# Four squares instead of two to a product with ones, in three RMS norms of a decoder layer

## What was changed

For norms 1, 2 and 3 (tiles 0 to 2 of the last) GpSimd adds four fp32 squares with three additions: two pairs in place, and then both to a bf16 tile. A tile's sum takes two products with ones. The fourth tile of norm 3 is in two halves: the first keeps its pairs (4 products), the second its 8 single squares. Norm 2's squares get four fp32 buffers of their own (sqy). Norm 0 is unchanged. All order tables are new; of them the rows for the ends and the norms are shown.

```diff
@@ -28,45 +28,43 @@
 
 
 ORDER_PE = """
-a8 f4 a f5 a7 f10 a4 f4 a4 f3 a4 f6 a4 f240 b f2 b f2 b f2 b f4 b f6 b3 f5 b3 f b f3 b f2 p f p b2 p2 b p4 s2 v2 q v2
...
-A8 u3 A4 u2 A2 u A4 u A4 u2 A8 B96 w6 c w2 c w2 c w2 c w2 c w3 c w5 c2 w6 c2 w5 c2 w3 c2 g c g c w8 c2 w4 c2 g w2 c
-w2 c2 g w2 c w2 g w6 c2 w2 c2 g c g c g c2 g243 d4 g7 d4 g4 d g5 d g d2 g6 d3 g4 d g2 d8
+a9 f5 a7 f10 a4 f7 a4 f2 a4 f7 a4 f247 b f2 b f5 b f4 b f6 b f b f4 p2 b p2 b p4 s2 v2 q v4 p v2 p v s2 v s2 q s p2 s
...
+q2 u q u3 q5 u3 q u q4 u3 A3 u A3 u2 A3 u2 A7 u4 A11 u A5 u A u2 A25 u2 B96 w21 c w c w24 c w2 c w4 g4 w4 c2 w6 g4 c
+w2 g3 c g240 d2 g5 d g3 d g12 d2 g3 d g3 d5 g3 d6
 """
 ORDER_ACT = """
-a8 f a4 f2 a3 f a f a4 f a2 f a2 f21 02 f60 b37 p4 b p b p b p5 v2 p2 v p3 q p v3 s p s2 q v3 q p3 v2 s q s2 v p4 q
...
+a12 f3 a4 f a4 f2 a2 f a2 f21 02 f60 b38 p4 b2 p7 v2 p3 v p4 v3 s q s2 v3 q p3 v s q v2 s2 q v2 q v p4 v2 s p s p2 s
...
 """
...
 ORDER_POOL = """
-l14 a8 F3 f F5 f F6 h2 F f F4 h6 b15 o3 b p2 s6 o p s3 p s4 p o p s4 p o s4 p s4 p s4 o p s4 p o s4 p o s4 p s4 p s4
-o p s8 p o s3 o A2 o2 A o7 A o13 A o2 A2 B2 A w B2 w B4 G6 g G4 g G7 g G5 d16
+l10 a2 l4 a6 F3 f F6 f F5 h3 f F2 h5 F3 b21 o b3 o2 p2 s6 o p s3 p s4 p o s4 o p s4 p s4 p s4 p o p s4 p o s4 p o s4
+p s4 p s4 p s4 o s3 p s o s3 A2 o2 A o10 A o13 A3 B2 A w B2 w B4 G3 c24 G3 g G4 g G8 g G4 d22
 """
...
 
 SEMS = (
@@ -84,7 +82,7 @@
     "wmA0", "wmA1", "mAg", "mAb", "mAt", "mAm",
     "wmB0", "wmB1", "wmB2", "wmB3", "mBg", "mBb", "mBt", "mBs", "mBm",
     "wo0", "wo1", "hr0", "hr1", "hr2", "hr3", "wout", "resw",
-    "sq2", "sum2", "ln2", "rstd2", "xn2",
+    "sq2", "add2", "sum2", "ln2", "rstd2", "xn2",
     "sq3", "add3", "sum3", "ln3", "rstd3", "xn3",
     "o0", "o1", "o2", "o3", "o4", "o5", "o6", "o7", "o8", "o9",
 )
@@ -242,6 +240,7 @@
     sqp = [place("sqp%d" % k, [128, 512], F32, X0 + 98304 + k * 2048) for k in range(4)]
     sqf = [place("sqf%d" % k, [128, 256], F32, X0 + 98304 + k * 1024) for k in range(8)]
     sqx = sq + [place("sqx%d" % k, [128, 512], BF16, X0 + 106496 + k * 1024) for k in range(2)]
+    sqy = [place("sqy%d" % k, [128, 512], F32, X0 + 57344 + k * 2048) for k in range(4)]
 
     whg = place("whg", [128, 8, 2048], BF16, X0 + 65536)
     T1, T2, T3, T4 = [place("T%d" % i, [128, 512], F32, X0 + i * 2048) for i in range(4)]
@@ -390,14 +389,15 @@
             i.then_inc(s["down%d" % f], 1)
             yield
 
-        def norm1_sums():
+        def norm_sums(which, before):
+
             for tt in range(4):
-                for q in range(4):
-                    n = 4 * tt + q
-                    pe.wait_ge(s["add1"], n + 1)
+                for q in range(2):
+                    n = 2 * tt + q
+                    pe.wait_ge(s["add%d" % which], 3 * n + 3)
                     if q == 0:
-                        pe.wait_ge(*((s["ln1"], tt) if tt else (s["ln0"], 4)))
-                    h.matmul(banks[7][:], lhsT=ones_bf[:], rhs=sqx[n % 4][:], start=q == 0, stop=q == 3).then_inc(s["sum1"], 1)
+                        pe.wait_ge(*((s["ln%d" % which], tt) if tt else before))
+                    h.matmul(banks[7][:], lhsT=ones_bf[:], rhs=sqx[n % 4][:], start=q == 0, stop=q == 1).then_inc(s["sum%d" % which], 1)
                     yield
 
         def hg_col(s_, kc, hh):
@@ -646,33 +646,26 @@
                     if dm % 4 == 3:
                         yield
 
-        def norm2_sums():
-            pe.wait_ge(s["acc"], 96)
-            for tt in range(4):
-                for c in range(8):
-                    pe.wait_ge(s["sq2"], 8 * tt + c + 1)
-                    if c == 0 and tt:
-                        pe.wait_ge(s["ln2"], tt)
-                    h.matmul(banks[7][:], lhsT=ones_bf[:], rhs=sq[c % 2][:], start=c == 0, stop=c == 7).then_inc(s["sum2"], 1)
-                    yield
-
         def norm3_sums():
             n = 0
             for i_, (tt, lo, hi) in enumerate(PARTS_LAST):
-                for q in range(4 if i_ < 4 else 8):
-                    if i_ < 4:
-                        pe.wait_ge(s["add3"], 4 * i_ + q + 1)
+                count = (2, 2, 2, 4, 8)[i_]
+                for q in range(count):
+                    if i_ < 3:
+                        pe.wait_ge(s["add3"], 3 * n + 3)
+                    elif i_ == 3:
+                        pe.wait_ge(s["add3"], 18 + q + 1)
                     else:
                         pe.wait_ge(s["sq3"], 32 + q + 1)
                     if q == 0:
                         pe.wait_ge(*((s["ln3"], i_) if i_ else (s["ln2"], 4)))
                     h.matmul(banks[7][:, 0:hi - lo], lhsT=ones_bf[:], rhs=sqx[n % 4][:, 0:hi - lo], start=q == 0,
-                             stop=q == (3 if i_ < 4 else 7)).then_inc(s["sum3"], 1)
+                             stop=q == count - 1).then_inc(s["sum3"], 1)
                     n += 1
                     yield
 
-        return {"a": norm0_sums(), "f": ffn(0), "b": norm1_sums(), "p": hg_proj(), "v": hg_vog(), "s": hg_state(), "q": att_proj(),
-                "u": att_units(), "A": merge_a(), "B": merge_b(), "w": out_proj(), "c": norm2_sums(), "g": ffn(1), "d": norm3_sums()}
+        return {"a": norm0_sums(), "f": ffn(0), "b": norm_sums(1, (s["ln0"], 4)), "p": hg_proj(), "v": hg_vog(), "s": hg_state(), "q": att_proj(),
+                "u": att_units(), "A": merge_a(), "B": merge_b(), "w": out_proj(), "c": norm_sums(2, (s["acc"], 96)), "g": ffn(1), "d": norm3_sums()}
 
 
     def scalar_streams(act):
@@ -721,10 +714,10 @@
                     n = 8 * tt + c
                     act.wait_ge(s["res0"], res_after(0, tt, c, 0))
                     if n >= 4:
-                        act.wait_ge(s["add1"], (n - 4) // 2 + 1)
+                        act.wait_ge(s["add1"], 3 * (n // 4 - 1) + (1, 3, 2, 3)[n % 4])
                     h.activation(out=sqp[n % 4][:], in_=hTs[0][:, tt, c, :], func=AF.Square).then_inc(s["sq1"], 1)
                     yield
-                act.wait_ge(s["sum1"], 4 * tt + 4)
+                act.wait_ge(s["sum1"], 2 * tt + 2)
                 act.wait_ge(*((s["rstd1"], tt) if tt else (s["rstd0"], 4)))
                 h.activation(out=lnv[:], in_=banks[7][:], func=AF.Ln, scale=1.0 / D, bias=EPS).then_inc(s["ln1"], 1)
                 yield
@@ -887,10 +880,11 @@
                 for c in range(8):
                     n = 8 * tt + c
                     act.wait_ge(s["resw"], n + 1)
-                    act.wait_ge(*((s["sum2"], n - 1) if n >= 2 else (s["sum1"], 16)))
-                    h.activation(out=sq[c % 2][:], in_=hTs[1][:, tt, c, :], func=AF.Square).then_inc(s["sq2"], 1)
-                    yield
-                act.wait_ge(s["sum2"], 8 * tt + 8)
+                    if n >= 4:
+                        act.wait_ge(s["add2"], 3 * (n // 4 - 1) + (1, 3, 2, 3)[n % 4])
+                    h.activation(out=sqy[n % 4][:], in_=hTs[1][:, tt, c, :], func=AF.Square).then_inc(s["sq2"], 1)
+                    yield
+                act.wait_ge(s["sum2"], 2 * tt + 2)
                 act.wait_ge(*((s["rstd2"], tt) if tt else (s["hos"], 16)))
                 h.activation(out=lnv[:], in_=banks[7][:], func=AF.Ln, scale=1.0 / D, bias=EPS).then_inc(s["ln2"], 1)
                 yield
@@ -909,18 +903,18 @@
                     if i_ < 3:
                         out = sqp[n % 4][:, :]
                         if n >= 4:
-                            act.wait_ge(s["add3"], (n - 4) // 2 + 1)
+                            act.wait_ge(s["add3"], 3 * (n // 4 - 1) + (1, 3, 2, 3)[n % 4])
                         else:
                             act.wait_ge(s["wout"], 32)
                     elif i_ == 3:
                         out = sqf[c][:, :]
-                        act.wait_ge(s["add3"], 12)
+                        act.wait_ge(s["add3"], 18)
                     else:
-                        out = sqx[(16 + c) % 4][:, 0:n_]
-                        act.wait_ge(s["sum3"], 16 + c - 3)
+                        out = sqx[(10 + c) % 4][:, 0:n_]
+                        act.wait_ge(s["sum3"], 10 + c - 3)
                     h.activation(out=out, in_=hTs[1][:, tt, c, lo:hi], func=AF.Square).then_inc(s["sq3"], 1)
                     yield
-                act.wait_ge(s["sum3"], 4 * (i_ + 1) if i_ < 4 else 24)
+                act.wait_ge(s["sum3"], (2, 4, 6, 10, 18)[i_])
                 act.wait_ge(*((s["rstd3"], i_) if i_ else (s["rstd2"], 4)))
                 h.activation(out=lnv[:, 0:n_], in_=banks[7][:, 0:n_], func=AF.Ln, scale=1.0 / D, bias=EPS).then_inc(s["ln3"], 1)
                 yield
@@ -1267,25 +1261,25 @@
                     h.dma_start(out=wd[f][:, jj, :], in_=wd_d[f][j]).then_inc(s["wd%d" % f], 16)
                 yield
 
-        def norm_pairs1():
-            for n in range(16):
-                pool.wait_ge(s["sq1"], 2 * n + 2)
-                pool.wait_ge(*((s["sum1"], n - 3) if n >= 4 else (s["sum0"], 32)))
```

(80 more changed lines are left out.)

## What the kernel has to compute

```python
def _rmsnorm(x, gain):
    xf = x.astype(jnp.float32)
    xf = xf * lax.rsqrt(jnp.mean(xf * xf, axis=-1, keepdims=True) + EPS)
    return xf.astype(x.dtype) * gain

h = x
h = h + 0.5 * _swiglu(_rmsnorm(h, ffn1_norm), ffn1_w_gate_up, ffn1_w_down)
h = h + _mixer(_rmsnorm(h, mix_norm), w_in, ...)
h = h + 0.5 * _swiglu(_rmsnorm(h, ffn2_norm), ffn2_w_gate_up, ffn2_w_down)
return _rmsnorm(h, final_norm)
```

## Where the time went without the edit

| | before |
|---|---|
| time, median of 3 | 1689.33 us (1688.74 to 1689.5) |
| the profiled execution | 1690.19 us, span of its slowest core 1688.7 us |
| spans of the 8 cores | 1684.2 to 1688.7 us, granted clock 0.993 to 0.997 |
| TensorE (PE) busy | 1632.9 us, 97% |
| VectorE (DVE) busy | 752.5 us, 45% |
| ScalarE (ACT) busy | 608.7 us, 36% |
| GpSimd (POOL) busy | 178.4 us, 11% |

### Its profile

How to read it: one execution, slowest core, us unless ns; L and a number is a source line. 1 busy time by engine, 2 the same in 40 slices (tenths; PEclk the granted TensorE clock), 3 DMA queues, 4 the chain that set the end, 5 groups by cost and what they waited for, 6 DMA issues and landing times.

```text
span 1688.7 us, 26591 instructions; the slowest of 8 cores (1684.2 to 1688.7 us)
## 1 busy us (share of the span) xinstructions
PE 1632.9 (97%) x9356; PEld 799.8 (47%) x9356; DVE 752.5 (45%) x1227; ACT 608.7 (36%) x1024; POOL 178.4 (11%) x283
## 2 busy tenths in 40 slices
PE   6999999999989999899999999899999999999997
PEld 2444444444434545456565664344444444444444
DVE  4414213311475576764556564554542421331137
ACT  4310110011346666666575754522431011001133
POOL 3100100100231222200000000100010010001012
PEclk9999999999989999999999999999999999999999
DMA  8430421155151001022122112543025032105105
GB/s 241 59 60 13 69 38 25 28 94 91 43 163 32 14 7 20 8 51 42 32 49 44 33 24 48 114 142 88 1 39 80 13 51 47 34 1 88 26 3 198
DMA packets 29600, 95.23 MB, mean 56 GB/s; under 512 B 3232, under 2 KB 5408, under 8 KB 26912
## 3 DMA queue, kind: packets, MB, share of 16 engines
q0 software_dynamic: 23472, 65.19, 22.5%
q1 hardware_dynamic: 6000, 28.34, 4.5%
HBM read 133.52 MB, written 16.78 MB: 89 GB/s over the span
## 4 chain that ended last, share of the span: by engine, by line
PE 92%; ACT 3%; DVE 2%; issue 2%; DMA 1%; POOL 1%; DVEq 0%; ACTq 0%; POOLq 0%
PE bank L388 18%; PE bank L361 18%; PE bank L349 17%; PE bank L511 9%; PE bank L525 5%; PE bank L410 5%; PE bank L596 3%; PE bank L642 3%; PE bank L617 3%; PE bank L580 2%; PE bank L439 2%; PE bank L604 2%; PE bank L628 2%; PE bank L561 1%; DMA s_hT<-xT 1%
## 5 line engine op out<-in xcount | busy, mean ns | idle before, releaser
L349 PE MATMUL bank<-s_xnT,s_wgu 128*128 128x512 bf16 x1408 | 335.6, 380 | 3.0 <-DVE s_xnT L977 2.6
L361 PE MATMUL bank<-s_xnT,s_wgu 128*128 128x512 bf16 x1408 | 332.6, 379 | 0.0
L999 DVE TENSOR_TENSOR s_actT<-s_sg,bank 128x512 bf16<-128x512 f32 x176 | 120.7, 687 | 455.3 <-PE bank L361 441.8
L715 ACT ACTIVATE s_sg<-bank 128x512 f32<-128x512 f32 x176 | 105.1, 597 | 605.9 <-PE bank L349 603.1
L388 PE MATMUL bank<-s_actT,s_wd 128*128 128x512 bf16 (+1 forms) x1472 | 307.9, 370 | 0.5 <-DVE s_hT L1021 0.5
L388 PEld LDWEIGHTS bank<-s_actT,s_wd 128*128 128x128 bf16 x1472 | 143.9, 98 | 161.3 <-issue 1.3
L349 PEld LDWEIGHTS bank<-s_xnT,s_wgu 128*128 128x128 bf16 x1408 | 137.7, 98 | 172.8 <-issue 8.2
L361 PEld LDWEIGHTS bank<-s_xnT,s_wgu 128*128 128x128 bf16 x1408 | 137.7, 98 | 165.8
L1021 DVE SCALAR_TENSOR_TENSOR s_hT<-bank,s_hT 128x512 f32<-128x512 f32 (+1 forms) x200 | 132.5, 669 | 141.1 <-PE bank L388 140.9
L511 PE MATMUL bank<-s_xnT,s_watt 128*128 128x512 bf16 x768 | 183.1, 379 | 2.7 <-ACT s_kR L824 1.9
L1153 DVE TENSOR_TENSOR s_tmp<-bank,s_bias 128x512 f32<-128x512 f32 (+1 forms) x200 | 101.0, 552 | 56.3 <-PE bank L561 37.7
(11 more groups left out here) (142 smaller groups left out, 1392.4 us busy)
## 6 DMA issues: line engine op xcount, KB each, us to landing
s_wgu<-wgu POOLq DMA_DIRECT2D x44, 512.0 KB, 6.1
s_wd<-wd POOLq DMA_DIRECT2D x44, 256.0 KB, 11.5
s_watt<-watt POOLq DMA_DIRECT2D x36, 256.0 KB, 3.6
hsp<-s_hT SPq DMA_DIRECT2D x4, 2048.0 KB, 7.6
s_hT<-hsp SPq DMA_DIRECT2D x4, 2048.0 KB, 9.7
s_hT<-xT POOLq DMA_DIRECT2D x6, 1024.0 KB, 27.2
outT<-s_hT SPq DMA_DIRECT2D x6, 1024.0 KB, 3.9
s_whg<-whg POOLq DMA_DIRECT2D x8, 512.0 KB, 14.6
```

Of the source, the lines that this page charges most:

```text
L349: i = h.matmul(banks[gb][:], lhsT=w[:, kc * 128:(kc + 1) * 128], rhs=xnT[:, kc, tsl(tt)], start=kc == 0, stop=kc == 7)
L361: i = h.matmul(banks[ub][:], lhsT=w[:, (8 + kc) * 128:(9 + kc) * 128], rhs=xnT[:, kc, tsl(tt)], start=kc == 0, stop=kc == 7)
L715: h.activation(out=sg[f][n % 2][:], in_=banks[n % 2][:], func=AF.Silu).then_inc(s["silu%d" % f], 1)
L999: h.tensor_tensor(out=actT[f][:, j - FFN_GROUPS[gi][0], tsl(tt)], in0=sg[f][n % 2][:], in1=banks[2 + n % 2][:], op=ALU.mult).then_inc(s["h ...
```

## Forecast, written ahead of the run

TensorE was taken to set the pace wherever the norms' sums run; 1689.3 - 8.1 (38 products at 0.214 us) - 0.5 = about 1681 us, range 1675 to 1688.

## Measured

The kernel needs nearly the same time, 0.42% less.

| | before | after |
|---|---|---|
| median of the undisturbed runs | 1689.33 us (5 runs, 1688.74 to 1689.82) | 1682.53 us (5 runs, 1682.15 to 1683.01) |
| ratio after to before | | 0.9958, 95% interval 0.9946 to 0.997 |
| span, median of the 8 cores in the trace | 1686.05 us | 1679.25 us |
| matmuls of the traced core | 9356 | 9318 |
| GpSimd busy | 178.4 us | 226.4 us |

The kernel before was run again with the experiments and took 1689.1 to 1689.5 us, so times from different comparisons can be set side by side to about 0.4 us.

A forecast was written before the change was run, and what follows sets the result against it.

The forecast's parts named there:

- Norm 2: Output projection stretch, TensorE full: 24 products with ones fewer at 0.214 us, 5.1 us won, the safest share.
- GpSimd keeps up: GpSimd's added additions, about 1.3 us each: four squares take about 3.9 us, against TensorE's 6.8 us for four new columns.
- Norm 1: Norm 1's sums, 16 products cut to 8, among matmuls except near the last token tile: 1.7 us won.
- a shorter stall behind them: TensorE's wait after norm 1: squares ahead of the recurrence's activations win back more than the added 1.3 us, some 1 us net.
- The mixer's new order: Mixer, 500 to about 1,130 us, reordered: only spread; blocked heads costing 2%, 12.6 us, would give about 1694 us.
- Norm 3: Norm 3's sums, 24 products cut to 18, among matmuls except near the last token tile: 1.3 us won.
- keeps its pairs and stays: Store tail at the kernel's end: claimed to keep its pairs of squares and stay as it was, no gain or loss.

## Review

### Why the prediction was right

The main cause of the measured 6.8 us is TensorE's time in the products with ones, and above all norm 2's, where a product now sums four squares and not one: that norm's stretch became 5.2 us shorter. It is shown three ways: with all 38 products put back and everything else left as changed, the kernel took 1691.25 us for 1682.53 (8.7 us back); with norm 2's 24 alone put back, 1687.33 us (4.8 us back); and with norm 2 alone changed in the old kernel, 1684.0 us for 1689.51 (5.5 us won).

Point by point:

- **Norm 2, forecast 24 products less at 0.214 us, 5.1 us.** Right, and the firmest term. From the start of the output projection to the last gate product of the second net every core takes 460.8 us before and 455.6 us after, 5.2 us less. In the 80 us that hold the sums TensorE was busy for 80.00 us both before and after, so a product that leaves is won in full. The price of 0.214 us, from 373 matmuls in 80 us, held; the mean of 379 ns in the profile's groups is the modelled length of one matmul, which overlaps the next, and would have given 9.1 us. The Trainium skill's page "TensorE: Matmul & The Clock Gate", section "Back-to-back issue gap", gives about 131 ns for 512 columns in a sustained stream and about 216 ns as an isolated gap. Here a sustained stream shows 214 to 215 ns, so the measurement goes with the second figure; by the first the sum would have been, as an estimate, 5.0 us for all 38 products.
- **GpSimd keeps up, forecast 3.9 us to add four squares against 6.8 us in which TensorE makes the columns they come from.** Right. The three additions take 1.27 us each, GpSimd's busy time rose from 178.4 to 226.4 us, and no product with ones in norm 2 waited for it. ScalarE's squares did, for 6.8 us in all on core 2, without cost. The Trainium skill's page "GPSIMD Engine Reference", section 1 (Specifications), says that it shares SBUF interfaces with VectorE, with contention for VectorE instructions that read two SBUF inputs or run in a two-port mode. What runs on VectorE beside the additions takes one of its two tiles from PSUM, so that condition is not tested here; the norm's application takes 742 ns for 741 before, the residual addition of 512 columns 691 ns in both, and VectorE's busy time is 752.5 us in both.
- **Norm 1, forecast 1.7 us for its 8 products and a shorter stall behind them** (some 1 us net by the text, 0.5 us in the sum). The stretch that holds norm 1 and the mixer became 2.45 us shorter, 2.2 was forecast. The products account for most of it: putting them back brought 1.95 us. The stall was not won. The new ScalarE table does put the last squares ahead of the recurrence's activations, and on core 2 the wait for the last sum fell from 2.92 to 0.69 us; but the next product of the recurrence now waits 3.46 us, not 2.27, and a later one 0.84 us. TensorE's waits between 430 and 520 us sum to 6.8 us before (2.9 + 2.3 + 1.4 + 0.2) and 7.0 us after (3.5 + 1.6 + 0.8 + 0.7 + 0.2 + 0.2). By these waits it is the recurrence's own first step on ScalarE and VectorE that fixes when TensorE can go on; no run tried it by itself.
- **The mixer's new order, forecast as spread alone, with a loss of 12.6 us as the way to end slower.** There was no loss but a gain, which the medians hide. From 540 us to the output projection TensorE waits about 2.7 us less (21.3 to 22.2 us before, 19.0 to 19.2 after, on the cores whose matmul records are complete), and with all products put back about 2.4 us less (19.1 to 19.5). Against it stand about 0.8 us more of waiting from 484 to 540 us and a lower granted clock after the change on half of the cores. Cores with the same granted clock at the stall compare like this: 1026.8 us before, 1023.6 to 1023.9 after, 1024.8 with all products back. So at the same clock the stretch is about 3 us shorter, and some 2 us of it are not the products'; this is one core before and one with the products back, and no run changed the mixer's order alone. That 2.45 us came out so near to 2.2 is in part luck: a gain on which no sum was put, against a stall that was not won and a lower clock.
- **Norm 3, forecast a gain of 1.3 us.** This step failed, in sign. The stretch from the last gate product to the end became 0.5 us longer, 72.6 us for 72.1. The six products were worth what was forecast (1.2 us more with them put back), but the rest of the change, the new order for the tail above all, lost about 1.7 us. The forecast said that the tail, where the last norm is applied and stored, "keeps its pairs and stays"; its work did, its order did not. TensorE's new table set two sums of the last 256 columns ahead of the last three units of the down product, and they waited 1.66 us for ScalarE's squares. With only those two sums moved behind the three units, the stretch took 71.4 us, 1.2 us less, and 0.7 us less than before the change. The rest of the lost 1.7 us, 0.5 us, was not tried by itself. The trace shows that a sum of the half tile just before those last columns now waits 0.70 us for GpSimd's pair, where the longest such wait was 0.19 us: the new table asks for that tile's first sum 1.9 us after the first of its squares starts, the old one 4.3 us (core 2). No sum of tiles 0 to 2, which have the added addition in series, makes TensorE wait there.
- **The start** was not forecast. The first down product begins 0.3 us later, and the first gate product moved from 17.9 to 20.6 us; most of that is made up for within the first net.

So the sum of 8.6 us (5.1 + 1.7 + 1.3 + 0.5) that was forecast for a time of 1681 us came out as 6.8 us mainly because norm 3 gave -0.5 us where +1.3 was put. Norm 2's term held by its own mechanism; that the stretch with norm 1 agrees to a quarter of a microsecond is the sum of a right term and of others that happened to cancel.

### What to carry to other kernels

Where TensorE is the only full engine, a partition sum done by products with ones is paid at the stream's price (here 0.214 us for 512 columns), and an idle GpSimd can buy it off with as many additions, each six times as long (1.27 us), so long as no product waits for them. Price a matmul by the number in a full stretch, not by its modelled duration. When order tables are made anew, read the last few microseconds of the tail on its own: a product that is moved ahead of work that could run costs most of its wait there (here 1.2 of 1.66 us), as little comes after it to fill in. And compare medians of a stretch only after a look at the granted clock of its cores: here a lower clock hid part of a gain from the order.

### What the runs showed of the hardware

The cores run the same instructions, yet differ by up to 3 us in the stretch of norm 1 and the mixer, and the slowest sets the time. The difference comes with the granted clock at and behind the stall at the end of norm 1. Busy time by stretch of the changed kernel, core 1, which took 1023.6 us for that stretch:

```profile
484.00:500.00 16.00, 10.23 (x40) 3.85 (x39) 13.51 (x22) 8.01 (x15) 8.48 (x9) 0.89 0.57 130
500.00:520.00 20.00, 18.39 (x97) 8.11 (x95) 7.49 (x16) 10.31 (x19) 2.37 (x4) 1.00 0.45 173
```

And core 2, which took 1026.6 us:

```profile
484.00:500.00 16.00, 10.45 (x39) 3.73 (x37) 13.70 (x23) 7.71 (x14) 8.89 (x9) 0.84 0.44 60
500.00:520.00 20.00, 18.45 (x85) 8.13 (x86) 5.66 (x13) 8.68 (x16) 2.37 (x4) 0.87 0.60 229
```

And the kernel before, core 6, with core 1's clock and 1026.8 us:

```profile
484.00:500.00 16.00, 10.29 (x41) 3.91 (x39) 10.29 (x17) 7.89 (x14) 7.06 (x7) 0.89 0.86 214
500.00:520.00 20.00, 18.83 (x99) 8.43 (x98) 10.03 (x19) 10.70 (x19) 2.37 (x4) 1.00 0.26 106
```

In the changed kernel both cores waited the same 3.46 us there, but core 2 was granted 0.87 of full speed in the 20 us that followed, core 1 1.00. A mean of 0.87 is 2.4 GHz with 1.2 GHz for about a quarter of the time. Length times (1 - clock) over both rows estimates the time lost at full speed: 1.8 us on core 1, 5.2 us on core 2. In the changed kernel cores 1, 5 and 7 lost 1.8 us and took 1023.6 to 1023.9 us, core 0 lost 3.3 and took 1024.8, and cores 2, 3, 4 and 6 lost 5.1 to 5.2 and took 1025.8 to 1026.6. In the old kernel core 6 lost 1.8 us and took 1026.8, six cores lost 3.3 to 3.5 and took 1027.2 to 1028.1, and core 5 lost 5.1 and took 1029.5. So the same idle time costs up to about 3 us more on one core than on another; no run here changed the stall to show what it would take to avoid it.
